# Moving projection work inside the levels of a chunked triangular inverse

**Trace summary.** The page is one execution under the profiler, slowest core; times in us unless marked ns, Lnnn a source line. Parts: engine busy times, 40 slices in busy tenths (PEclk is TensorE's granted clock), DMA queues, the critical chain, the costliest instruction groups (busy, mean ns, idle before and its releaser), DMA issues. The chain is left out here.

```text
span 4241.5 us, 85385 instructions
## 1 busy us (share of the span) xinstructions
PE 3596.7 (85%) x33418; PEld 2828.2 (67%) x33418; DVE 1528.9 (36%) x2877; ACT 1219.6 (29%) x2599; POOL 915.8 (22%) x558
## 2 busy tenths in 40 slices
PE   4898898888996779689999768999999966778997
PEld 3776676666775558478888556766677744646875
DVE  1434344343323654200024334535454336621023
ACT  3332232222222332321111333324242223333212
POOL 2211111111111112132223142111111112224443
PEclk7999999999998889889999979999999988889998
DMA  3333323223224333012211123222223232322321
GB/s 136 103 102 93 99 69 101 92 85 96 95 86 147 131 100 131 21 55 64 64 45 65 55 71 97 82 83 76 88 69 95 74 103 64 120 62 79 99 84 65
DMA packets 249194, 365.32 MB, mean 86 GB/s; under 512 B 158368, under 2 KB 159648, under 8 KB 248112
## 3 DMA queue, kind: packets, MB, share of 16 engines
q1 hardware_dynamic: 230320, 292.21, 22.8%
q0 software_dynamic: 4736, 36.14, 2.3%
q10 hardware_dynamic: 13824, 32.51, 1.9%
HBM read 291.60 MB, written 69.21 MB: 85 GB/s over the span
## 5 line engine op out<-in xcount | busy, mean ns | idle before, releaser
L267 PE MATMUL banks<-hx_rounded,branch_weights_high 128*128 128x512 f32 (+1 forms) x1664 | 663.6, 399 | 130.9 <-POOL slot_rounded L1481 73.9
L1486 POOL TENSOR_TENSOR slot_rounded<-slot,branch_weights_high 128x512 fp32r<-128x512 f32 x240 | 314.7, 1332 | 1833.3 <-ACT branch_weights_high L877 1798.3
L267 PE MATMUL banks<-hx_high,weight_parts 128*128 128x512 f32 (+1 forms) x1584 | 565.4, 357 | 65.7 <-POOL weight_parts L2054 51.8
L268 PE MATMUL banks<-resid_rounded,branch_weights_high 128*128 128x512 f32 (+1 forms) x1664 | 592.8, 356 | 0.0
L269 PE MATMUL banks<-hx_rounded,slot_rounded 128*128 128x512 f32 (+1 forms) x1664 | 591.5, 355 | 0.0
L268 PE MATMUL banks<-hx_low,weight_parts 128*128 128x512 f32 (+1 forms) x1584 | 565.0, 357 | 0.0
L269 PE MATMUL banks<-hx_high,weight_parts 128*128 128x512 f32 (+1 forms) x1584 | 562.8, 355 | 0.0
L267 PEld LDWEIGHTS banks<-hx_rounded,branch_weights_high 128*128 128x128 f32 x1664 | 321.6, 193 | 233.7 <-issue 134.7
L267 PEld LDWEIGHTS banks<-hx_high,weight_parts 128*128 128x128 f32 x1584 | 302.0, 191 | 112.3 <-POOL weight_parts L2054 53.4
L894 ACT ACTIVATE arena<-banks 128x512 f32<-128x512 f32 (+1 forms) x200 | 103.0, 515 | 947.5 <-PE banks L269 947.1
L269 PEld LDWEIGHTS banks<-hx_rounded,slot_rounded 128*128 128x128 f32 x1664 | 322.5, 194 | 45.7
(11 more groups left out here) (214 smaller groups left out, 5498.7 us busy)
## 6 DMA issues: line engine op xcount, KB each, us to landing
slot<-in_w_mix SPq DMA_DIRECT2D x120, 512.0 KB, 3.7
slot<-in_w_ada SPq DMA_DIRECT2D x96, 512.0 KB, 4.8
slot<-in_w_ffn_in SPq DMA_DIRECT2D x88, 512.0 KB, 3.5
arena<-chunk_inputs SPq DMA_DIRECT2D x48, 640.0 KB, 4.2
slot<-in_w_ffn_out SPq DMA_DIRECT2D x44, 512.0 KB, 3.5
chunk_inputs<-arena SPq DMA_DIRECT2D x80, 256.0 KB, 3.2
side_projections<-arena ACTq DMA_DIRECT2D x32, 384.0 KB, 2.5
slot<-in_w_up SPq DMA_DIRECT2D x48, 256.0 KB, 4.5
```

What stands on the lines that cost most here:

```text
L267: first = nc.tensor.matmul(out, w_hi, x_hi, start=start, stop=False)
L268: nc.tensor.matmul(out, w_hi, x_lo, start=False, stop=False)
L1486: last = nc.gpsimd.tensor_tensor(slots_r[t % 3][:, half], slots[t % 3][:, half], WIN_HI[t % 3][:, half], ALU.subtract)
```

**Timings so far.**

| what | value |
|---|---|
| median of three runs | 4237.91 us (4236.36 to 4238.1) |
| profiled execution, its own time | 4243.2 us |
| its span in the trace | 4241.5 us |
| TensorE busy | 3596.7 us, 85% |
| VectorE / ScalarE / GpSimd busy | 36% / 29% / 22% |
| 2900 to 3000 us (scan of layer 2): TensorE / VectorE busy, granted clock | 95.58 us / 57.01 us, 1.00 |
| 1000 to 1100 us (scan of layer 1): TensorE / VectorE busy, granted clock | 87.47 us / 34.25 us, 0.95 |
| one 64x64 matmul of L1297 | 226 ns mean |
| one 64x64 matmul of L1286 | 218 ns median |

**Task.**

```python
def step(S, inp):
    r, w, k, v, a, b = inp
    sa = einsum('dbhij,dbhj->dbhi', S, a)
    S = S * w[..., None, :] + sa[..., :, None] * b[..., None, :] + v[..., :, None] * k[..., None, :]
    y = einsum('dbhij,dbhj->dbhi', S, r)
    return S, y
...
conv_x, rz_x, lg_x, att_x, gate_x = split(hx @ w_in, IN_SPLITS)
conv_c, rz_c, lg_c, att_c, gate_c = split(hc @ w_in, IN_SPLITS)
```

**Patch.** One list is edited. The shares of the gaps 1 to 10 were all 1.25; now the gaps 1, 3, 5, 7, 9 (between a level's first product and its second products) get 0.0 and the gaps 2, 4, 6, 8, 10 (behind the second products, ahead of the next level's first product) get 2.5. The sum of the list stays 18.1. The filler's steps and their order are the same; where each falls moves, and with it the gap numbers by which ScalarE and VectorE place their own work.

```diff
         COST = [0.36, 0.68]
-        SHARE = [2.6] + [1.25] * 10 + [1.2, 0.9, 0.9]
+        SHARE = [2.6] + [0.0, 2.5] * 5 + [1.2, 0.9, 0.9]
```

**Forecast.** TensorE was taken to set the scan's pace. Some 0.04 us a level over 240 levels (10 us), on top VectorE lateness (24 us) and a few us for filler, led to 4270 us, range 4230 to 4325.

**Outcome.** The edit cost 0.55% of the run time.

The changed kernel takes 4264.59 us (median of six runs, 4260.33 to 4270.23) against 4238.84 us for the kernel before (six runs, 4236.36 to 4249.57). The ratio is 1.0055, with a 95% interval of 1.0039 to 1.0071: slower by about 26 us. The profiled execution took 4267.75 us, its span is 4266.0 us.

The account below looks back on a forecast made before the run.

Parts of the forecast that it names:

- The direction and the cause: In the scan, second products now wait for VectorE's masking: slower, 4270 us, chance 0.70 of over 0.2%.
- The round trip's length: Per scan level, second products start about 0.84 to 0.88 us after the first product, adding 0.22 to 0.26 us.
- The difference of the two: Per scan level, 0.22 to 0.26 us of added wait against 0.2 us saved: some 0.04 us lost.
- The strongest way to the other side: In the scan, switching matmul kinds costs 0.35 us, VectorE nearly always free; levels gain 0.1 us: 4213 us; faster chance 0.17.
- VectorE coming late: In the scan, VectorE's in-order operations of about 1 us delay maskings, stopping TensorE: 0.1 us a level, 24 us.
- A few us for bunched filler: In the scan, the filler's small products, waiting for ScalarE to empty their bank, follow more closely: a few us more.
- All 240 levels alike: In the scan, the loss of some 0.04 us a level was multiplied by 240 levels, giving 10 us.

**Why the prediction was right in its direction and size, and where its sum was off.**

**The direction and the cause: right.** I forecast 4270 us from 4238, slower, because the emptied gap had hidden the round trip through VectorE that the second products must make: TensorE's first product, the masking on VectorE, and back. The kernel took 4264.59 us against 4238.84. The main cause is that round trip: about 0.47 us for each of 240 levels. With the second products reading the previous level's masked result, which waits for nothing, the changed kernel takes 4153.49 us, 111 us less (its inverse is then not the right one). The same edit in the kernel before, where nothing waited for the masking, is worth 7 us (4235.09 against 4241.76). What the change saves, one excursion of TensorE to projection matmuls per level, is worth less: with that edit in both, the new shares make the kernel 82 us faster (4153.49 against 4235.09).

**The round trip's length: built rightly, 0.06 to 0.10 us too short.** The prediction put the second products 0.84 to 0.88 us after the first product; the trace of the kernel after has 0.94 (1032.66 to 1033.60), and 0.52 where they need not wait. The masking starts after 0.50 us, as forecast, and takes 0.29; then 0.15 us pass until TensorE starts, where I had put one signal of 0.05. The first 0.50 us hold a 64x64 matmul's own 0.22. The Trainium skill, TensorE: Matmul & The Clock Gate, section "Single matmul latency", gives (398 + N) / 2.4 ns at the high clock for a bfloat16 matmul over the full array, 193 ns for 64 columns as an estimate by it; the 218 ns median of these float32 matmuls on a 64x64 part of the array is 13% above it.

**The difference of the two: right in sign, too small.** I counted 0.2 us of the excursion as saved, and had its other end, 0.10 us, in the 0.62 us after which the projection matmuls started in the kernel before; that gave a loss of 0.04 us a level. By the starts of the instructions an excursion costs 0.29 us between the two products and 0.05 more in the second products, 0.34 in all; by the length of layer 2's scan with and without excursions, 0.28 to 0.32. The round trip costs 0.42 and 0.05, 0.47 in all. The difference is 0.13 us a level, and what was missing is the return from VectorE to TensorE. Both ends of an excursion are changes between matmuls on the whole array and matmuls on 64x64 parts. The Trainium skill, TensorEngine Tiling (Array Packing), section "Key Properties", says that changing the tiling mode drains TensorE. The traces fit this, with about 0.20 us lost on the way to the whole array and 0.09 on the way back; that the drain is the cause was not tested, as the number format changes at the same places.

**The strongest way to the other side: its conditions held, its outcome did not.** It asked for excursions that cost 0.35 us with both ends and a VectorE that is nearly always free, and would then have gained 0.1 us a level. The excursions cost 0.34, and VectorE's lateness came to 0.03 us a level. But one end of the excursion lies in the 0.62 us from which the added wait was counted, so it was counted twice.

**VectorE coming late: wrong in its size.** I added 0.1 us a level, 24 us, because VectorE carries operations of about 1 us and is 57% busy in layer 2. In layer 2 the 112 waits for the masking sum to 30.8 us, 0.275 us each, against 0.25 in a level where VectorE was free: 0.03 us of lateness. In the level of the kernel after that starts at 1032.66 us, VectorE's operation of 0.95 us starts behind the masking, beside TensorE's second products (both at 1033.60); whether that is so in most levels was not counted.

**A few us for bunched filler: the size right, the place not.** The forecast gave them to the small products that wait for ScalarE to empty a bank. In layer 2 their idle time did not grow (10.5 to 9.6 us); that before the projection matmuls did, from 15.6 to 22.7 us, 0.06 a level. So layer 2's loss adds up to 0.13 + 0.03 + 0.06 = 0.22 us a level, and its scan measured 0.20.

**All 240 levels alike: wrong.** This is the step that failed outright. Layer 2's scan went from 845.8 to 870.1 us, 0.20 us a level, more than the 0.14 that I summed; layer 1's from 1063.0 to 1062.5. With the new shares in layer 2 alone the kernel takes 4264.95 us, in layer 1 alone 4245.21 (ratio 1.0009, 0.9995 to 1.0022). In the scan of layer 1 TensorE had waited 60.6 us for the modulation rows' weights, whose loads stand behind waiting stores and chunk loads in the sync engine's program. These waits fell to 33.2 us and so paid for the loss. With these loads issued ahead they are gone in both kernels, and the new shares cost 57.8 us (4222.77 against 4165.01) instead of 26: layer 1 then loses 42.3 us, of which up to 20 are the clock's. The predicted total was near by luck: a loss per level that was too small met a count of paying levels that was too large.

**What stays open.** Why the waits for the loads fell is shown only in part. With the round trips left out, so that TensorE was not delayed, they still fell from 54.9 us under the old shares to 42.2 under the new; the delay itself took another 9 (42.2 to 33.2). The first part comes with where the work falls in the gaps, and no run says how. Without the late loads layer 1 loses 42.3 us and layer 2 20.5. In layer 1 TensorE ran 45 us at 1.2 GHz with the old shares and 86 with the new, in layer 2 24 with both; that is enough for the difference, but why the clock fell with the new shares is open.

**What to carry to other kernels.**

Filler between two dependent steps is worth the round trip that it hides (here 0.47 us) less what it costs to change to it and back (here about 0.34 us between whole-array and 64x64 matmuls). Measure both from the starts of instructions, against a level that makes neither, since the idle column showed only 0.28 of the 0.47. Before a cost per step is multiplied by the number of steps, look in each stretch for a wait that can shrink by as much, such as one for a load that is issued late for another reason. That wait is worth removing by itself: placing the loads ahead in the queue's program made the kernel before 1.9% faster (4165.01 against 4244.3 us).

**What the runs showed of the hardware that I had not expected.**

One excursion to whole-array matmuls between two groups of 64x64 matmuls costs 0.28 to 0.34 us beyond its work, some two thirds of a full round trip through VectorE and back. And in the scan of layer 1 the granted clock rose with the waits for loads removed: 0.94 over 224.6 to 1287 us in the kernel before, where TensorE stood still for up to 7.7 us at a time, 0.98 with the loads issued ahead. The scan got shorter by 83.7 us (1063.0 to 979.3) though only about 60 us of waits went; the rest is TensorE's busy time, which fell from 954.15 to 931.53 us for the same matmuls.
